# Up projections of a gated MLP with the weights stationary, so that their results come out as channels x tokens

## The edit

The first three chunks of `up_a` in each layer stay as they are (`UP_TOKEN = 3`). From the fourth on, the weights are stationary, 128 x 128 at a time, and u moves. Its high and low parts lie side by side for each block of 128 channels (`u_hl`), so one matmul of 512 columns gives w high by u high in columns 0 to 255 of a bank and w high by u low in columns 256 to 511; w low by u high, 256 columns wide, is added to the latter half. A half chunk (g or a) takes a pair of banks; three pairs are used in turn, banks 4 and 5 among them. Results are channels x tokens already, and `hidden_T` is not called for these chunks. ScalarE copies the second halves of a pair to SBUF (`g_lower`, `a_lower`), VectorE adds the first halves (`half_sum`), and `hidden` reads the sums from SBUF. In the last unit of a chunk the g half is finished first. The small last chunk of `up_b` works in the same way with one block of 128 channels in each half.

```diff
@@ -97,6 +97,17 @@
 UP_ORDER = [(0, 0), (1, 0), (0, 1), (1, 1), (2, 0), (2, 1)] + [(c, j) for j in (2, 3) for c in (0, 1, 2)]
 UP_BANKS = (2, 0, 6)
 UP_END = {UP_ORDER.index((c, 3)): c for c in range(3)}
+UP_TOKEN = 3
+UP_ROUND = (2, 0, 4)
+DOWN_BANKS = {"down_a": (4, 2, 0, 4), "down_b": (2, 0, 4, 2)}
+
+
+def up_t(layer, name, c):
+
+
+    n = c - UP_TOKEN if name == "up_a" else c
+    at = (FT_A // 2 - UP_TOKEN + FT_B // 2 + 1) * layer + n + (FT_A // 2 - UP_TOKEN if name == "up_b" else 0)
+    return n, at, UP_ROUND[2 * n % 3], UP_ROUND[(2 * n + 1) % 3]
 
 QKV_FIRST = [(c, j) for j in range(4) for c in (0, 1)]
 
@@ -194,8 +205,8 @@
         r_gate = region(D * 4)
         gate = place("gate", [P, D], r_gate)
         r_u = region(2 * KT * S * 4)
-        uhi = place("u_hi", [P, KT, S], r_u, f32r)
-        ulo = place("u_lo", [P, KT, S], r_u + KT * S * 4, f32r)
+        uhl = place("u_hl", [P, KT, 2, S], r_u, f32r)
+        uhi, ulo = uhl[:, :, 0, :], uhl[:, :, 1, :]
         x = place("x_tok", [P, NT, D], region(NT * D * 4))
         r_w = region(48 * 1024)
         r_aux = region(16 * 1024)
@@ -236,6 +247,8 @@
         lnp = place("ln_params", [P, 2, D], r_aux)
 
         g_tok = place("hid_tok", [P, NT, NCOL], r_s)
+        g_sum = place("g_sum", [P, 2, S], r_s)
+        a_sum_t = place("a_sum", [P, 2, S], r_s + 2048)
         gc = place("conv", [P, 2, S], r_s + 4096)
         h32 = place("h_f32", [P, 2, S], r_s + 6144)
         y_tmp = place("y_gated", [P, NT, NCOL], r_s + 8192)
@@ -272,7 +285,9 @@
         rsum = small[:, 180:184].rearrange("p (b t) -> p b t", b=2)
         rinv = small[:, 184:188].rearrange("p (b t) -> p b t", b=2)
 
-        bank = [ctx.enter_context(nc.psum_tensor(f"bank{i}", [P, NCOL], f32)) for i in range(8)]
+        pair = [ctx.enter_context(nc.psum_tensor(f"banks{i}", [P, 2, NCOL], f32)) for i in (0, 2, 4)]
+        bank = [pair[i // 2][:, i % 2, :] for i in range(6)]
+        bank += [ctx.enter_context(nc.psum_tensor(f"bank{i}", [P, NCOL], f32)) for i in (6, 7)]
         T = bank[4:6]
         ada_p = bank[6]
 
...
@@ -349,6 +369,17 @@
 
         GATE_NO = {(0, 2): 1, (0, 5): 2, (1, 2): 3, (1, 5): 4}
         ROW_SRC = 15
+
+        def evacuated(key, c):
+
+            layer, name = key
+            t = FT_A // 2 - UP_TOKEN + FT_B // 2 + 1
+            less = t * layer
+            if name in ("down_a", "up_b"):
+                less += FT_A // 2 - UP_TOKEN
+            if name == "down_b":
+                less += t
+            return 2 + PH[key]["chunk"] + c - less
 
         block = ctx.enter_context(nc.Block())
 
...
@@ -520,22 +551,35 @@
                     for j in range(2, own + 2):
                         if j >= own and not more and c == hi - 1:
                             continue
+                        if key[1] in ("up_a", "up_b") and j == own + 1:
+                            g_lower(*key, c)
                         hi_unit(unit_no(key, c, j), ph["kts"][j] * NCOL if j < own else UNIT)
                         if j == 2 and mid:
                             mid(c)
-                    if tail:
-                        tail(c)
+                    if key[1] in ("up_a", "up_b"):
+                        a_lower(*key, c)
+
+            def g_lower(layer, name, c):
+
+                n, at, b, _ = up_t(layer, name, c)
+                nf = 1 if name == "up_b" and c == 11 else 2
+                act.wait_ge(g_full, at + 1)
+                nc.scalar.activation(g_sum[:, 0:nf, :], pair[b // 2][:, 0:nf, S:2 * S], ACT.Copy).then_inc(g_low, 1)
+
+            def a_lower(layer, name, c):
+
+                n, at, _, b = up_t(layer, name, c)
+                nf = 1 if name == "up_b" and c == 11 else 2
+                act.wait_ge(w_used, unit_no((layer, name), c, 2 if nf == 1 else 4))
+                nc.scalar.activation(a_sum_t[:, 0:nf, :], pair[b // 2][:, 0:nf, S:2 * S], ACT.Copy).then_inc(a_low, 1)
 
             def hid_out(key):
 
                 def tail(c):
-                    width = 2 * P if key[1] == "up_b" and c == 11 else NCOL
-                    first = key[1] == "up_a" and c < 3
-                    b = UP_BANKS[c] if first else 2 * (c % 2)
-                    act.wait_ge(w_used, PH[key]["unit"] + UP_ORDER.index((c, 3)) + 1 if first else
-                                unit_no(key, c, 2 if width < NCOL else PH[key]["n"]))
+                    b = UP_BANKS[c]
+                    act.wait_ge(w_used, PH[key]["unit"] + UP_ORDER.index((c, 3)) + 1)
                     for t in range(NT):
-                        ins = nc.scalar.activation(g_tok[:, t, 0:width], bank[b + t][:, 0:width], ACT.Copy)
+                        ins = nc.scalar.activation(g_tok[:, t, :], bank[b + t][:, :], ACT.Copy)
                     ins.then_inc(acc_free, 1)
                 return tail
 
@@ -716,9 +760,14 @@
                 q = H_LAYER * layer + H0[name] + c
                 f = (0 if name == "up_a" else FT_A) + 2 * c
                 col = C_CONV + layer * 4 * FT + f
-                act.wait_ge(h_T, q + 1)
+                token = name == "up_a" and c < UP_TOKEN
+                if token:
+                    act.wait_ge(h_T, UP_TOKEN * layer + c + 1)
+                else:
+                    act.wait_ge(g_added, up_t(layer, name, c)[1] + 1)
                 for k in range(nf):
-                    ins = nc.scalar.activation(gc[:, k, :], T[1][:, k * S:(k + 1) * S], ACT.Identity,
+                    src = T[1][:, k * S:(k + 1) * S] if token else g_sum[:, k, :]
+                    ins = nc.scalar.activation(gc[:, k, :], src, ACT.Identity,
                                                scale=cols[:, col + 2 * FT + k:col + 2 * FT + k + 1],
                                                bias=cols[:, col + 3 * FT + k:col + 3 * FT + k + 1])
                 ins.then_inc(h_bias, 1)
...
@@ -880,6 +930,8 @@
                         if key[1] == "up_a" and c == 4 and j in (3, 4):
                             ln_affine(2 * key[0], j - 1)
                         beside(unit_no(key, c, j - 2))
+                        if key[1] in ("up_a", "up_b") and j == own:
+                            g_add(*key, c)
 
             def u_lo(g, dst_kt, slot):
                 dve.wait_ge(u_hi_done, g + 1)
...
@@ -989,24 +1043,42 @@
                     ins = nc.vector.tensor_tensor(x[:, t, cs], x[:, t, cs], lnp[:, 1, cs], ALU.add)
                 ins.then_inc(sem("ln_affine"), 1)
 
+            def half_sum(to, b, nf):
+
+                both = pair[b // 2]
+                return nc.vector.tensor_tensor(to[:, 0:nf, :], both[:, 0:nf, 0:S], to[:, 0:nf, :], ALU.add)
+
+            def g_add(layer, name, c):
+
+                n, at, g_bank, _ = up_t(layer, name, c)
+                dve.wait_ge(g_low, at + 1)
+                half_sum(g_sum, g_bank, 1 if name == "up_b" and c == 11 else 2).then_inc(g_added, 1)
+
             def hidden(layer, name, c, nf=2):
 
                 q = H_LAYER * layer + H0[name] + c
                 f = (0 if name == "up_a" else FT_A) + 2 * c
                 col = C_CONV + layer * 4 * FT + f
+                token = name == "up_a" and c < UP_TOKEN
                 dve.wait_ge(h_bias, q + 1)
                 for tap, lag, s in ((1, 1, h_tap), (0, 2, h_conv)):
                     for k in range(nf):
                         at = col + tap * FT + k
-                        ins = nc.vector.scalar_tensor_tensor(
-                            gc[:, k, lag:S], T[1][:, k * S:(k + 1) * S - lag],
-                            cols[:, at:at + 1], gc[:, k, lag:S], ALU.mult, ALU.add)
+                        src = T[1][:, k * S:(k + 1) * S - lag] if token else g_sum[:, k, 0:S - lag]
+                        ins = nc.vector.scalar_tensor_tensor(gc[:, k, lag:S], src, cols[:, at:at + 1],
+                                                             gc[:, k, lag:S], ALU.mult, ALU.add)
                     ins.then_inc(s, 1)
                     if tap:
                         dve.wait_ge(h_tap, q + 1)
+                a_of = T[0][:, 0:nf * S].rearrange("p (k s) -> p k s", k=nf)
+                if not token:
+                    at = up_t(layer, name, c)[1]
+                    dve.wait_ge(a_low, at + 1)
+                    half_sum(a_sum_t, up_t(layer, name, c)[3], nf).then_inc(a_added, 1)
+                    dve.wait_ge(a_added, at + 1)
+                    a_of = a_sum_t[:, 0:nf, :]
                 dve.wait_ge(h_gelu, q + 1)
-                nc.vector.tensor_tensor(h32[:, 0:nf, :], T[0][:, 0:nf * S].rearrange("p (k s) -> p k s", k=nf),
-                                        gc[:, 0:nf, :], ALU.mult).then_inc(h_mul, 1)
+                nc.vector.tensor_tensor(h32[:, 0:nf, :], a_of, gc[:, 0:nf, :], ALU.mult).then_inc(h_mul, 1)
                 dve.wait_ge(h_hi, q + 1)
                 at = slice(2 * c, 2 * c + nf)
                 nc.vector.tensor_tensor(hlo[:, at, :], h32[:, 0:nf, :], hhi[:, at, :].bitcast(f32), ALU.subtract
@@ -1028,7 +1100,7 @@
```

(136 more changed lines are left out.)

## What the kernel has to compute

```python
D_MODEL, SEQ, DEPTH, FFN_DIM, CONV_WIDTH = 2048, 256, 2, 5504, 3

def conv_ffn(u, w_up, conv_w, conv_b, w_down):
    S_ = u.shape[1]
    h = u @ w_up
    a, g = h[..., :FFN_DIM], h[..., FFN_DIM:]
    gp = jnp.pad(g, ((0, 0), (CONV_WIDTH - 1, 0), (0, 0)))
    gc = conv_b
    for i in range(CONV_WIDTH):
        gc = gc + gp[:, i:i + S_, :] * conv_w[i]
    return (jax.nn.gelu(gc) * a) @ w_down
...
for l in range(DEPTH):
    sh1, sc1, g1, sh2, sc2, g2 = jnp.split((cond @ w_ada[l] + b_ada[l])[:, None, :], 6, axis=-1)
    u = x * (1.0 + sc1) + sh1
    y = ...                                   # mixer: 2048 -> ... -> 2048
    x = layer_norm(ALPHA * x + (1.0 + g1) * y, ln_g[l, 0], ln_b[l, 0])
    u = x * (1.0 + sc2) + sh2
    y = conv_ffn(u, w_up[l], conv_w[l], conv_b[l], w_down[l])
    x = layer_norm(ALPHA * x + (1.0 + g2) * y, ln_g[l, 1], ln_b[l, 1])
```

## The kernel as it stood

| | us |
|---|---|
| median of 3 runs | 2389.59 (2388.73 to 2394.89) |
| profiled execution, span | 2389.7 |
| PE busy | 2235.9 (94%) |
| weight loads busy, overlapping PE | 1847.2 (77%) |
| DVE busy | 1676.3 (70%) |
| ACT busy | 1011.7 (42%) |
| three main products (lines 1249, 1251, 1258) in the chain that ended last | 25%, 25%, 24% of the span |
| transposes of the hidden rows (line 1307), 344, busy | 45.5 |
| mean granted TensorE clock, share of full speed | 0.971 |

### Its profile

How to read it: one execution, slowest core, us unless ns; L and a number is a source line. 1 busy time by engine, 2 the same in 40 slices (tenths; PEclk the granted TensorE clock), 3 DMA queues, 4 the chain that set the end, 5 groups by cost and what they waited for, 6 DMA issues and landing times.

```text
span 2389.7 us, 25941 instructions
## 1 busy us (share of the span) xinstructions
PE 2235.9 (94%) x10251; PEld 1847.2 (77%) x10251; DVE 1676.3 (70%) x1598; ACT 1011.7 (42%) x1012; POOL 8.6 (0%) x19
## 2 busy tenths in 40 slices
PE   4799998799999999999899999987999999999996
PEld 3687776688878888888678888866888788888885
DVE  6789888859877777777856665568598645555455
ACT  2345343354443444443345444433544434444432
POOL 1000000000000000000000000000000000000000
PEclk9899998899999999999999999989999999999998
DMA  9899679858879878779867675579588566556463
GB/s 371 322 408 341 243 281 330 311 169 306 310 232 317 306 259 288 266 258 309 294 217 270 225 257 175 195 248 325 171 305 312 188 201 203 187 183 191 161 196 122
DMA packets 392218, 612.52 MB, mean 256 GB/s; under 512 B 21113, under 2 KB 205073, under 8 KB 390562
## 3 DMA queue, kind: packets, MB, share of 16 engines
q1 hardware_dynamic: 391442, 610.52, 74.0%
q0 software_dynamic: 448, 0.25, 0.0%
q10 hardware_dynamic: 208, 0.10, 0.0%
HBM read 608.70 MB, written 2.10 MB: 256 GB/s over the span
## 4 chain that ended last, share of the span: by engine, by line
PE 80%; DVE 8%; DMA 5%; issue 3%; ACT 3%; SPq 1%; DVEq 0%; ACTq 0%
PE bank L1249 25%; PE bank L1251 25%; PE bank L1258 24%; DMA ada_w<-in_w_ada 3%; DVE ada_acc_alt L832 2%; DVE ada_acc L832 2%; PE bank L1307 2%; DVE w_lo L821 2%; ACT w_hi L512 1%; DMA ada_w_more<-in_w_ada 1%; PE bank L1272 1%; PE bank L1269 1%; DMA w_raw<-in_w_qkv 1%; DMA w_raw<-in_w_in_ab 0%; DVE x_tok L902 0%
## 5 line engine op out<-in xcount | busy, mean ns | idle before, releaser
L821 DVE TENSOR_TENSOR w_lo<-w_raw,w_hi 128x2048 fp32r<-128x2048 f32 x380 | 847.9, 2233 | 459.0 <-ACT w_hi L512 388.0
L512 ACT ACTIVATE w_hi<-w_raw 128x2048 fp32r<-128x2048 f32 x380 | 710.3, 1870 | 971.6 <-PE bank L1251 691.2
L1249 PE MATMUL bank<-w_hi,u_hi 128*128 128x512 f32 (+1 forms) x2176 | 868.5, 400 | 27.7 <-DVE u_lo L886 26.8
L1251 PE MATMUL bank<-w_hi,u_lo 128*128 128x512 f32 (+1 forms) x2176 | 851.4, 392 | 0.0
L1258 PE MATMUL bank<-w_lo,u_hi 128*128 128x512 f32 (+1 forms) x2176 | 532.6, 388 | 6.4 <-DVE w_lo L821 6.4
L1249 PEld LDWEIGHTS bank<-w_hi,u_hi 128*128 128x128 f32 x2176 | 417.8, 192 | 118.7 <-issue 32.8
L1251 PEld LDWEIGHTS bank<-w_hi,u_lo 128*128 128x128 f32 x2176 | 417.6, 192 | 84.3 <-issue 2.9
L1258 PEld LDWEIGHTS bank<-w_lo,u_hi 128*128 128x128 f32 x2176 | 405.4, 188 | 90.0 <-DVE w_lo L821 7.6
L1249 PE MATMUL bank<-w_hi,hid_hi 128*128 128x512 f32 x688 | 271.1, 394 | 0.0
L1251 PE MATMUL bank<-w_hi,hid_lo 128*128 128x512 f32 x688 | 268.6, 390 | 0.0
L832 DVE SCALAR_TENSOR_TENSOR ada_acc<-ada_w,silu_c,ada_acc 128x1024 f32<-128x1024 f32 x179 | 229.1, 1280 | 20.0 <-DMA ada_w<-in_w_ada 14.1
(11 more groups left out here) (189 smaller groups left out, 1169.8 us busy)
## 6 DMA issues: line engine op xcount, KB each, us to landing
ada_w<-in_w_ada SPq DMA_DIRECT2D x352, 512.0 KB, 6.6
w_raw<-in_w_up SPq DMA_DIRECT2D x344, 512.0 KB, 4.8
w_raw<-in_w_down SPq DMA_DIRECT2D x152, 512.0 KB, 4.8
w_raw<-in_w_qkv SPq DMA_DIRECT2D x96, 512.0 KB, 4.7
w_raw<-in_w_in_ab SPq DMA_DIRECT2D x64, 512.0 KB, 8.1
ada_w_more<-in_w_ada SPq DMA_DIRECT2D x32, 512.0 KB, 10.3
w_raw<-in_w_out_ab SPq DMA_DIRECT2D x32, 512.0 KB, 5.2
w_raw<-in_w_o SPq DMA_DIRECT2D x32, 512.0 KB, 4.8
```

The costliest lines, as they stand in the source:

```text
L512: nc.scalar.activation(whi[:, u % HL_SLOTS, 0:width], raw[:, u % RAW_SLOTS, 0:width], ACT.Copy).then_inc(w_hi, 1)
L821: nc.vector.tensor_tensor(wlo[:, u % HL_SLOTS, 0:width], raw[:, u % RAW_SLOTS, 0:width], whi[:, u % HL_SLOTS, 0:width].bitcast(f32), ALU.s ...
L1249: nc.tensor.matmul(banks[t][:, 0:width], h_at(kt, t), w, start=first and n == 0, stop=False)
L1251: ins = nc.tensor.matmul(banks[t][:, 0:width], l_at(kt, t), w, start=False, stop=False)
```

## Forecast, written ahead of the run

The prediction took TensorE to set the pace in the up projections and summed -32 (transposes) - 7 (old waits) + 16 (units) + 2 (stalls) = -21 us, giving 2368 us, range 2350 to 2388.

## On the chip

About level: a run takes 0.28% less time than it did.

| | before | after |
|---|---|---|
| median time, us | 2389.59 (2386.66 to 2394.89, 9 runs) | 2384.07 (2379.76 to 2386.66, 9 runs) |
| profiled span, us | 2389.7 | 2379.6 |
| PE busy, us | 2235.9 | 2223.1 |
| matmuls | 10251 | 11043 |
| DVE busy, us | 1676.3 | 1721.3 |

The ratio of the times is 0.9972, 95% interval 0.9964 to 0.9981: 4.5 to 8.6 us faster. The medians lie 5.5 us apart, about a quarter of the 21 us that were forecast.

What follows compares the result with a forecast made beforehand.

Steps and rivals of the forecast that it cites:

- The unit: Up-projection units of 16 wide and 16 narrow matmuls take 5.55 us, 0.11 more; about 16 us added over 148 units.
- The transposes: Between up-projection units on TensorE, removing the transposes of 38 chunks saves 0.87 us per insertion, 32 us in all.
- The old waits: TensorE's waits for the token copies, 9.3 us in six waits, mostly go with the transposes; 7 us counted.
- The new waits: Bank reuse waits for VectorE's gate sum after a chunk's first eight matmuls; 1 to 2 us slack, 2 us charged for stalls.
- strongest way to a slower kernel: VectorE gives gate sums late, TensorE stands 1.5 us at each of 38 chunk borders: +57 us, 2424 us; slower 0.11.

## Looking back

### Why the prediction got the direction right and the size wrong

**Outcome.** The forecast was 2368 us, 21 us less; measured were 2384.07 us against 2389.59, ratio 0.9972 (0.9964 to 0.9981). The main cause of the small gain is that TensorE now waits for VectorE's gate sum at the first two borders between weight-stationary chunks of each layer (chunks in which the weights stand still and u moves). The trace shows four waits of 1.0, 4.0, 1.0 and 4.0 us. The units that hold them took 6.90 and 11.21 us in layer 0 and 6.90 and 12.47 us in layer 1, instead of 5.57: 15.2 us in all. With the gate sum alone moved ahead at these borders the first had no wait, the second 1.6 us instead of 4.0, and the kernel took 2374.55 us, 9.5 us less. With VectorE's list put in another order throughout up_a (the gate sum directly behind the low weights, two layer-norm pieces a layer moved later), no such wait was left and the kernel took 2371.99 us, ratio 0.9920 (0.9903 to 0.9936): 12 us of the gain came back.

**The unit: right mechanism, size a little low.** The prediction charged 16 us for units of 16 wide and 16 narrow matmuls, 5.55 us each against 5.44, over 148 units. The trace shows 5.57 us, 0.13 us more than before, in 144 of them: 18.7 us. The other four, two at the end of each up_b, had been 48 narrow matmuls and 5.75 us, so they became 0.7 us shorter in all, which the prediction overlooked: about 18 us. With half of the low blocks left out and the others' narrow matmuls made wide, at the same number of columns, the unit went back to 5.44 us and the kernel to 2366.23 us, which shows that the count of matmuls and weight loads is what costs. The Trainium skill (TensorE: Matmul & The Clock Gate, Back-to-back issue gap) gives N/2.4 + 2.5 ns for an isolated warm matmul; by that figure the two units would take 5.18 and 5.20 us, an estimate that leaves almost no difference, and the measured spacing with a weight load before each matmul decides against it here.

**The transposes: right.** The prediction said that taking out the transposes between units saves 0.87 us for each eight, 32 us in all. With eight of them put back in 36 chunks the trace grew by 31.8 us (0.88 each) and the time by 29.8 us. They lay on TensorE's own path, not in slack.

**The old waits: right, and a bit more.** I expected 7 us from TensorE's waits for ScalarE's copies of a chunk (the token copies), which the transposes needed; these waits fell by 7.8 us, from 9.3 to 1.5, while two new waits for such a copy, 1.8 us together, came with the first weight-stationary chunks. One of the old ones, the wait of 3.38 us at the end of up_b in layer 1, had a second price: the matmuls behind it started 0.42 us apart instead of 0.23. The stretch from the last unit of up_b into the first of down_b went from 16.87 to 11.06 us there, transposes and wait together.

**The new waits: this step failed.** The prediction put the slack of VectorE's gate sum at 1 to 2 us and charged 2 us in all for stalls; they came to 15.2 us. The only rows on VectorE that it went by were a stretch of up_b (72% busy, 78% with the new sums). The charge held for up_b, where no wait came at 79%. In up_a the first chunks behind the token chunks, those left with u stationary, have affine pieces of the layer norm besides their adaLN rows. The kernel before shows it (busy time of PE, PEld, DVE, ACT and POOL, then the granted clock, DMA share and GB/s):

```profile
532.40:561.30 28.90, 28.90 (x138) 24.11 (x136) 26.77 (x32) 14.08 (x14) 0.00 (x0) 1.00 0.77 267
```

VectorE is busy 26.77 of 28.90 us there, 93%, and TensorE had no wait: nothing that it needed soon stood late in VectorE's list. The change put something there: the bank of the old chunk is wanted 1.8 us into the next one, and the sum that frees it came behind 2.5 us of affine work and, at the second border, 1.2 us of an adaLN row. With the gate sum moved ahead and two affine pieces a layer moved to later chunks the stretch stayed as busy, 94%, and no wait was left: the order decided here, not the share. The prediction named late gate sums at every chunk border as its strongest way to a slower kernel. That mechanism was the right one. It counted 38 borders; at 34 of them the bank is wanted after eight matmuls, and it came true at four.

**A price I had left out.** The wait of 3.96 us cost 5.64 us in layer 0 and as long a wait 6.90 us in layer 1. The granted clock of the changed kernel in layer 0 shows why (busy time by engine, first the wait, then the matmuls behind it; the granted clock is the third column from the end):

```profile
557.00:561.19 4.19, 0.23 (x2) 0.00 (x0) 4.16 (x7) 0.00 (x0) 0.00 (x0) 0.96 0.75 233
561.19:564.50 3.31, 3.31 (x8) 2.67 (x9) 3.31 (x2) 0.00 (x0) 0.00 (x0) 0.54 0.87 346
564.50:568.00 3.50, 3.50 (x24) 3.21 (x23) 1.31 (x2) 2.90 (x3) 0.00 (x0) 1.00 0.98 315
```

Behind the wait the clock is 0.54 of full speed, near the lower level of 1.2 GHz, and eight matmuls take 3.50 us instead of 2.11; then it is 1.00 again, the full 2.4 GHz. In layer 1 the clock stayed low for longer (PE's timeline); there the sixteen low matmuls behind the eight were slow too, 3.09 us instead of 2.08:

```profile
1753.03 3.78 PE L1382 MATMUL banks<-u_hl,w_hi 128*128 128x512 f32 x8 [3.96 <-DVE g_sum L1049]
1756.61 3.09 PE L1390 MATMUL banks<-u_hl,w_lo 128*128 128x256 f32 x16
```

The Trainium skill (TensorE: Matmul & The Clock Gate, What's actually happening) says that the array's clock is halved after idle time, and the trace agrees. Behind the waits of 1.0 to 1.6 us in these runs the eight matmuls took 2.11 or 2.12 us. Such a wait lengthened its unit by 0.3 us more than its own length (6.90 us instead of 5.57 for a wait of 1.04).

**Sum with what was measured:** -34 for the transposes (a unit with them before took 6.24 us for 5.44, and the next one 0.12 more: 0.92 x 37), about -9 for old waits and the slow matmuls behind one of them, +18 for the units, +15 for the waits for the gate sum with their slow matmuls, +2 for the new waits for a token copy: about -8 us by this rough sum, beside 8.3 us less in the changed stretches of the traces and 5.5 us less in the medians. Against the forecast of -32, -7, +16 and +2, the first three terms moved by 2 us each and cancel in part; the miss is the last one, 2 us put for stalls and 17 measured. Why the clock stayed low longer behind one 4 us wait than behind the other, which made 1.3 us, was not tested.

### What to carry to other kernels

When a change makes an engine's result free a buffer that TensorE wants soon, look at that engine's list in each stretch where the buffer turns over, the busiest first, and ask what stands ahead of the result; its mean share says little about it: at 79% no wait came, and in a stretch with 93% in the kernel before, waits of 1 and 4 us came with the result last in the list and none, at 94%, with it ahead and part of the long work moved later. Put the short instruction that frees the buffer ahead of long work that nobody waits for. Price more matmuls at equal columns by their spacing in the trace, not by columns alone.

### What the runs showed of the hardware

- In the up projections a single wait of TensorE of 3.1 to 4.5 us was followed by matmuls at half the clock (granted 0.50 to 0.54 of full speed) for 3 to 6 us, in the changed kernel (4.0 us), with transposes put back (3.1 us) and with wide low matmuls (4.5 us). Behind waits of 1.0 to 1.6 us the matmuls kept full speed.
- At the same number of columns, 16 matmuls of 256 columns with their weight loads took 1.91 us and 8 of 512 columns 1.82 us, the low weights stationary in both.
- Eight float32 transposes of 128 x 128 between two units cost 0.88 us of TensorE's time.
